# GLA updates by head pairs with both chunks in turn; GLA outputs and attention P·V with both halves in turn

**Profile.** One profiled execution on the slowest core, in us unless ns is written; L12 is line 12 of the kernel. 1 busy time (PEld: TensorE's weight loads), 2 busy tenths in 40 slices (PEclk: granted clock), 3 DMA queues, 4 the chain that ended last, 5 costly groups with the idle time before them and its releaser, 6 DMA issues.

```text
span 1806.7 us, 28010 instructions
## 1 busy us (share of the span) xinstructions
PE 1754.2 (97%) x8526; PEld 1421.5 (79%) x8526; DVE 1046.3 (58%) x1284; ACT 861.3 (48%) x1115; POOL 244.1 (14%) x346
## 2 busy tenths in 40 slices
PE   7999999999999999989999999999999999999985
PEld 6888888888888777768888877678888888888862
DVE  3113545551101343664444866399999999999946
ACT  3132322331212555522231232188888888888843
POOL 0011122211010000020000004131111212111100
PEclk9999999999999999999999999999999999999998
DMA  7242323322133423684323622699999999999747
GB/s 261 98 123 100 118 86 125 125 84 87 72 115 134 146 94 104 217 317 166 117 94 114 245 86 74 219 408 421 385 391 387 386 393 387 392 383 388 300 162 292
DMA packets 116682, 388.33 MB, mean 215 GB/s; under 512 B 23825, under 2 KB 31249, under 8 KB 92050
## 3 DMA queue, kind: packets, MB, share of 16 engines
q1 hardware_dynamic: 90466, 315.26, 46.9%
q0 software_dynamic: 26160, 72.31, 10.9%
HBM read 335.21 MB, written 69.14 MB: 224 GB/s over the span
## 4 chain that ended last, share of the span: by engine, by line
PE 90%; DMA 4%; DVE 3%; issue 1%; ACT 1%; SPq 0%; POOL 0%; DVEq 0%; ACTq 0%; POOLq 0%
PE ps L897 48%; PE ps L1210 19%; PE ps L1233 9%; PE ps L1061 2%; PE ps L996 2%; PE ps L1150 2%; PE ps L1159 1%; PE ps L1023 1%; PE ps L1074 1%; PE ps L948 1%; DMA a_n<-arena 1%; DMA y_n<-arena 1%; PE ps L1220 1%; PE ps L1012 1%; DMA arena<-in_x 1%
## 5 line engine op out<-in xcount | busy, mean ns | idle before, releaser
L1298 ACT ACTIVATE act_h<-arena 128x1024 fp32r (+2 forms) x292 | 293.3, 1015 | 76.3 <-PE ps L1233 38.5
L2099 DVE TENSOR_TENSOR act_l<-arena,act_h 128x1024 fp32r<-128x1024 f32 x256 | 307.3, 1222 | 15.3 <-ACT act_h L1298 7.7
L897 PE MATMUL ps<-act_h,wgt_h 128*128 128x512 f32 x752 | 296.4, 394 | 8.4 <-DVE wgt_l L1676 6.8
L1298 ACT ACTIVATE arena<-ps 128x512 f32<-128x512 f32 (+5 forms) x245 | 143.4, 604 | 331.2 <-PE ps L897 263.2
L897 PE MATMUL ps<-act_l,wgt_h 128*128 128x512 f32 x752 | 293.3, 390 | 0.0
L897 PE MATMUL ps<-act_h,wgt_l 128*128 128x512 f32 x752 | 293.3, 390 | 0.0
L1298 ACT ACTIVATE wgt_h<-arena 128x1024 fp32r (+2 forms) x216 | 221.8, 1050 | 89.7 <-PE ps L897 40.1
L1676 DVE TENSOR_TENSOR wgt_l<-arena,wgt_h 128x1024 fp32r<-128x1024 f32 (+1 forms) x88 | 102.0, 1187 | 268.4 <-ACT wgt_h L1298 264.2
L897 PE MATMUL ps<-wgt_h,act_h 128*128 128x512 f32 (+1 forms) x640 | 248.8, 389 | 1.3 <-DVE wgt_l L1676 0.8
L897 PE MATMUL ps<-wgt_h,act_l 128*128 128x512 f32 (+1 forms) x640 | 243.3, 380 | 0.0
L897 PE MATMUL ps<-wgt_l,act_h 128*128 128x512 f32 (+1 forms) x640 | 243.2, 380 | 0.0
(11 more groups left out here) (191 smaller groups left out, 2502.6 us busy)
## 6 DMA issues: line engine op xcount, KB each, us to landing
arena<-in_expert_w_gate SPq DMA_DIRECT2D x64, 1024.0 KB
arena<-in_expert_w_up SPq DMA_DIRECT2D x64, 1024.0 KB
arena<-in_expert_w_down SPq DMA_DIRECT2D x64, 1024.0 KB
arena<-in_w_in SPq DMA_DIRECT2D x12, 2048.0 KB, 9.7
z_t<-arena POOLq DMA_DIRECT2D x56, 256.0 KB, 2.3
arena<-z_t SPq DMA_DIRECT2D x40, 256.0 KB, 3.2
arena<-y_n SPq DMA_DIRECT2D x16, 512.0 KB, 7.5
kv_n<-arena POOLq DMA_DIRECT2D x24, 256.0 KB, 2.3
```

Of the source, the lines that this page charges most:

```text
L897: ins = pe.matmul(out, left(x, k), right(y, k), start=k == 0 and (x, y) == (0, 0), stop=k == KC - 1 and x == 1)
L1298: return act.activation(out, in_, f, **kw)
L2099: dve.tensor_tensor(dst[:, w * c:w * (c + 1), :], arrived(src, m, b, slice(w * c, w * (c + 1))), f(high[:, w * c:w * (c + 1), :]), ALU.sub ...
```

**Timings so far.**

| | before |
|---|---|
| time, median of 3 | 1812.53 us (1810.54 to 1815.49) |
| the profiled execution | 1808.81 us, its span 1806.7 us |
| granted TensorE clock, mean of the span | 0.991 |
| busy: PE / DVE / ACT / POOL | 97% / 58% / 48% / 14% |
| chain that ended last: PE / DMA / DVE | 90% / 4% / 3% |
| lines of that chain: 1061, 1023, 1074 | 2%, 1%, 1% |

**Reference program.**

```python
# GLA, per chunk of 64 tokens, per head (dk 128, dv 256); the state is updated before it is read
k_dec = kh * jnp.exp(total[:, :, None] - cum)
gamma = jnp.exp(total)
S = S * g[..., None] + jnp.einsum('bshd,bshe->bhde', kd, vc)
o = q^T S_{end of chunk}          # intra- and inter-chunk part together
# sliding-window attention, per chunk of 64 queries and a band of 128 keys
probs = e / (jnp.sum(e, -1, keepdims=True) + jnp.exp(sink - m))
o = jnp.einsum('bhgnqk,bnkhd->bnqhgd', probs, vb)
```

**Modification.** It reorders the small matmuls, and no arithmetic is changed. P times V runs over the KV heads outside and the output half inside. `updates(t, g)` does heads 2g and 2g + 1, each for chunk 0 and chunk 1 in turn, chunk c into bank 4 + c; `states(t, g)` follows for that pair, both chunks, with a wait between the chunks. `outputs(t)` runs over the heads outside and the chunks inside, and waits for the states of each pair. In VectorE's queue `states(t, 0)` comes before `log_decays(t + 1)`. The load of the low-rank rows has a semaphore of its own, which the final stores use later, so that their counts start at `F_ST`; the wait for keys and values moves to `decayed_keys`.

```diff
-                    for r in range(2):
-                        for g in range(KVH):
+                    for g in range(KVH):
+                        for r in range(2):
                             ins = pe.matmul(bank(6)[CHUNK * r:CHUNK * (r + 1), g * P:(g + 1) * P],
                                             vst[j % 2][:, g * HD:(g + 1) * HD],
                                             pT3[:, 2 * g:2 * g + 2, CHUNK * r:CHUNK * (r + 1)],
...
-                pe.wait_ge(g_ld[t % 2], 32 * (t // 2 + 1))
+                pe.wait_ge(lr_ld[t % 2], 16 * (t // 2 + 1))
...
-            def updates(t, c):
-                if c == 0:
+            def updates(t, g):
+                if g == 0:
                     pe.wait_ge(gg_kd, t + 1)
-                pe.wait_ge(gs_up, t * 2 * GH + GH * c)
-                lo = CHUNK * c
-                for h in range(GH):
-                    ins = pe.matmul(bank(4, 2)[:, h * GV:(h + 1) * GV],
-                                    kdec[lo:lo + CHUNK, h * GK:(h + 1) * GK],
-                                    kvst[t % 2][lo:lo + CHUNK, SL + h * GV:SL + (h + 1) * GV],
-                                    start=True, stop=True)
+                pe.wait_ge(gs_up, t * 2 * GH + GH * g)
+                for j in range(2):
+                    h = 2 * g + j
+                    for c in range(2):
+                        lo = CHUNK * c
+                        ins = pe.matmul(bank(4 + c)[:, j * GV:(j + 1) * GV],
+                                        kdec[lo:lo + CHUNK, h * GK:(h + 1) * GK],
+                                        kvst[t % 2][lo:lo + CHUNK, SL + h * GV:SL + (h + 1) * GV],
+                                        start=True, stop=True)
                 ins.then_inc(gu_mm, 1)
...
-                for c, st in enumerate((st_a, st_b)):
-                    pe.wait_ge(gs_up, t * 2 * GH + GH * (c + 1))
-                    for h in range(GH):
+                for h in range(GH):
+                    if h % 2 == 0:
+                        pe.wait_ge(gs_up, t * 2 * GH + GH * (h // 2 + 1))
+                    for c, st in enumerate((st_a, st_b)):
                         ins = pe.matmul(bank(6, 2)[CHUNK * c:CHUNK * (c + 1), h * GV:(h + 1) * GV],
                                         gqst[t % 2][:, h, CHUNK * c:CHUNK * (c + 1)], st[:, h, :],
                                         start=True, stop=True)
...
             def decayed_keys(t):
                 dve.wait_ge(gg_dec, t + 1)
+                dve.wait_ge(g_ld[t % 2], 16 * (t // 2 + 1))
...
-            def states(t, c):
-                new, old = (st_a, st_b) if c == 0 else (st_b, st_a)
-                dve.wait_ge(gu_mm, t * 2 + (c + 1))
-                for h in range(GH):
-                    dve.scalar_tensor_tensor(new[:, h, :], old[:, h, :], gam[t % 2][:, h, c:c + 1],
-                                             bank(4, 2)[:, h * GV:(h + 1) * GV], ALU.mult, ALU.add
-                                             ).then_inc(gs_up, 1)
-                dve.wait_ge(gs_up, t * 2 * GH + GH * (c + 1))
+            def states(t, g):
+                dve.wait_ge(gu_mm, t * 2 + (g + 1))
+                for c, (new, old) in enumerate(((st_a, st_b), (st_b, st_a))):
+                    for j in range(2):
+                        h = 2 * g + j
+                        dve.scalar_tensor_tensor(new[:, h, :], old[:, h, :], gam[t % 2][:, h, c:c + 1],
+                                                 bank(4 + c)[:, j * GV:(j + 1) * GV], ALU.mult, ALU.add
+                                                 ).then_inc(gs_up, 1)
+                    dve.wait_ge(gs_up, t * 2 * GH + GH * g + 2 * (c + 1))
...
             for t in range(NT - 1):
+                states(t, 0)
                 log_decays(t + 1)
-                states(t, 0)
                 states(t, 1)
```

More of the change, by code:

```diff
@@ L343, in build @@
             sem("f_rows"), sem("f_added"), sem("f_mean"), sem("f_std"), sem("f_centred"), sems("f_out", 2))
+        f_st = sems("f_stored", 2)
+        F_ST = 16 * (NT // 2)
         z_held = p_ld + xp_ld
+        lr_ld = f_st
         Z_HELD = (16 * (NT // 2),) * 2 + (16 * 2 * NT,) * 2
-        f_st = sems("f_stored", 2)
         t_sp = t_act = t_pe = t_dve = t_pool = sem("tick")
@@ L456, in gla_load_kv, with gla_load_lr @@
                 sp.dma_start(kvst[j], kv_d[bass.ds(t * P, P), :]).then_inc(g_ld[j], 16)
-                sp.dma_start(lrst[j][0:RANK, :], lr_d[:, bass.ds(t * P, P)]).then_inc(g_ld[j], 16)
+            def gla_load_lr(t, j):
+                sp.dma_start(lrst[j][0:RANK, :], lr_d[:, bass.ds(t * P, P)]).then_inc(lr_ld[j], 16)
             def gla_load_q(t, j):
@@ L463, in _ @@
             for j in range(2):
+                gla_load_lr(j, j)
                 gla_load_kv(j, j)
@@ L492, in gla_next @@
             def gla_next(t):
+                sp.wait_ge(gg_mm, t + 1)
+                gla_load_lr(t + 2, t % 2)
                 sp.wait_ge(gu_mm, t * 2 + 2)
@@ L706, in _ @@
             for j in range(2):
-                sp.wait_ge(f_st[j], 16 * (NT // 2))
+                sp.wait_ge(f_st[j], F_ST + 16 * (NT // 2))
         @block.gpsimd
@@ L2182, in normed @@
                 if n > 1:
-                    dve.wait_ge(f_st[j], 16 * (n // 2))
+                    dve.wait_ge(f_st[j], F_ST + 16 * (n // 2))
                 dve.wait_ge(f_n, n + 1)
```

**Outcome.** Run time went down by 1.7%.

The changed kernel takes 1781.34 us (1780.0 to 1784.2, 4 runs), against 1811.87 us for the kernel before (1810.54 to 1815.49, 4 runs). The ratio is 0.9829, with a 95% interval of 0.9816 to 0.9842: 30.5 us less.

What follows compares the result with a forecast made beforehand. TensorE, busy for 97% of the span, was taken to bound the kernel. P times V 9.0 us, updates 15.6 and outputs 7.2 together save 32 us, giving 1781 us, range 1774 to 1799.

Steps and rivals of the forecast that it cites:

- TensorE bounds these stages, and what it saves counts: Attention and GLA: TensorE, busy for 97% of the span, bounds the kernel; all 32 us saved lie on its path.
- The pace: 59 ns for 128 columns, 118 ns for 256: P times V, updates, outputs: alternating halves overlap like the scores' quarters, from 94 ns (128 columns), 240 and 174 ns (256).
- The outputs' term: GLA outputs: 16 instructions each gain 56 ns, 0.90 us per tile, 7.2 us in 8 tiles.
- Whether column halves overlap as well, not only quarters: P times V and outputs: only quarters were seen overlapping; if column halves do not, 15.6 us remain, 1797 us.
- That alternation is what makes them overlap: P times V, GLA updates and outputs: alternating halves overlap as the scores' quarters do, together worth 32 us.
- VectorE's new order costs nothing: GLA: four state updates move into VectorE's 2.17 us idle before the log decays, about as long as they last; no cost.
- Slower, 1828 us, if alternation loses what column halves had: P times V and outputs go to 120 and 240 ns, updates unchanged, adding 6.7 and 8.4 us; slower had chance 0.03.

**Why the prediction was right.**

The prediction was 1781 us, and 1781.3 were measured. The main cause is the one it named: matmuls that fill half of the array run side by side with matmuls of the other half. With the new order kept but both chunks of the updates read from the same 64 partitions, a call of the updates took 1.92 us again, as before the change; on different partitions it takes 1.06. That the figure came out to 0.3 us is luck: the forecast gain was 32 us, 1.5 more than the medians show and 4.5 more than the three stages themselves gained.

**TensorE bounds these stages, and what it saves counts.** Right. TensorE was busy for 97% of the span before and after. The attention ended 7.4 us earlier, 16 x 0.49 = 7.8 us by the shorter P times V. The GLA was 21.1 us shorter, of which 1.6 come from a stretch of lower clock, which the changed kernel's profiled execution did not have there.

**The pace: 59 ns for 128 columns, 118 ns for 256.** Near enough: P times V 64 ns (1.02 us for 16), the outputs 117 (1.88 for 16), the updates 133 (1.06 for 8). As terms: P times V gained 7.8 us where 9.0 were forecast, the updates 16 x 0.86 = 13.8 where 15.6 were, the outputs 8 x 0.91 = 7.3 where 7.2 were. That is 28.9 us instead of 32, and the medians show 30.5, with an interval of the ratio that spans 28.6 to 33.3 us. The outputs' term is a gross one: in the last two tiles, where no pass of the projection stands between the updates and the outputs, TensorE now waits 2.6 us for VectorE's states, and the outputs of these two tiles gained 0.8 and -0.2 us instead of 0.9 each. Summed over every call in the two traces, the three stages gained 7.69, 13.75 and 6.09 us, 27.5 together; what makes the other 3 us of the medians' difference stays open, and single runs scatter by as much.

**Whether column halves overlap as well, not only quarters.** This was the open point, with 1797 us if they did not. They do: with the column halves alone taken in turn the kernel took 1799.8 us, 0.9932 of the kernel before, with P times V at 1.02 us and the outputs at 1.87. With that part left out of the change and the updates' pairs kept it took 1796.55 us, 0.9903. The saving grows with the columns that stream through, 30 ns per instruction at 128 columns and 57 at 256 with the same 64-column weights, so it is not one weight load hidden per instruction.

**That alternation is what makes them overlap.** Right in effect, too narrow as a reason. With both chunks of a pair of heads in one call but all of chunk 0 first, the updates still took 1.07 us. With P times V and the outputs in runs of four instructions per half they took 1.07 and 1.92 us, almost what strict alternation gives. In these runs TensorE started work on the other half up to four instructions after the one it stood at, ahead of its turn. So what the updates gained came from having both chunks in one call: before, a call held one chunk only, and eight instructions on the same rows had nothing beside them. And the old runs of eight in the outputs and in P times V were already half overlapped: of the sixteen outputs, the eight in the middle started in pairs. That is why they cost 174 and 94 ns and not more, a difference from the updates' 240 ns that the prediction saw and did not explain.

**VectorE's new order costs nothing.** Right where the log decays stand: in a tile in the middle they still wait 0.54 us for ScalarE after the four state updates that were put ahead of them. The longer wait in the last two tiles is not its doing, for the outputs there follow straight on the updates whose states they need, as they did before the change.

**Slower, 1828 us, if alternation loses what column halves had.** It did not come.

The Trainium skill's page "TensorE: Matmul & The Clock Gate", in its part 3 on packing small matmuls, has matmuls on different row or column groups run concurrently; the traces agree, with 1.92 to 1.06 us for two row halves and 2.79 to 1.88 us for two column halves. For the rows this is shown by the run with both chunks on the same 64; for the columns only the order was varied, and no run put both on one half.

**What to carry to other kernels.**

Where a matmul fills only 64 rows or 64 columns of the array, put matmuls of the other half within four instructions of it (two float32 matmuls, the reach seen here), in the same stretch between waits; the order inside is then nearly free. To find such places, compare the time per column of small matmuls in the timeline, start to start: 0.94 ns here for one half alone (240 ns for 256 columns) against 0.46 for quarters in turn (59 ns for 128). When the staging is moved to bring both halves together, look at the first and last tiles, where no other work covers the wait for the next engine.

**What the runs showed of the hardware that was not expected.**

TensorE started matmuls of one half ahead of earlier ones of the other half. Eight updates issued as four on rows 0 to 63 and then four on rows 64 to 127 started in pairs, 0.22 us from pair to pair, while eight on the same rows started one by one, 0.22 us apart. With runs of eight the overlap covered the eight in the middle, so the reach seen is four instructions, that is two float32 matmuls. The records do not name the half, but the weight load with the second run's wait started at 641.68 us, ahead of three matmuls of the first run. What sets the reach was not tried. The Trainium skill's page "TensorE: Matmul & The Clock Gate", part 3, says that matmuls start and end strictly in program order; these starts do not fit that, and the measurement decides.

The granted clock fell to 0.58 in the stretch from 667 to 671 us of the kernel before, part of it at the lower of the two levels, 1.2 GHz. TensorE had been busy throughout the 3 us before and stayed so. That tile took 1.6 us more than its neighbours (22.36 us instead of 20.76), which is a part of how single executions differ; what set it off stays open.
